# The SSD stage's sample-state product as one F32R pass over 96 stacked rows, with the first sequence's product moved to a later place in its group

## The chip, the core and the metric

The kernel runs on one core of a Trainium2 chip. The metric is device microseconds of one execution, as the median of several runs. One further execution was taken with the hardware profiler; all rows below come from it.

## The reference, cut to what is computed

One inference step of a decoder with two layers. Layer 0 is gated retention, layer 1 a gated Mamba-2 mixer (SSD); each is `x + Mixer(RMSNorm(x))`, and a final RMSNorm follows. The same weights serve a prompt (1 sequence of 1024 positions, zero states) and samples (8 sequences of 8 positions, each with states of its own). D is 1024, the SSD layer has 32 heads in 8 groups of 4, head dimension 64, state dimension 128. The part that the change touches is the new state of each sample sequence:

```python
def step(s, inp):                      # one chunk; a sample sequence is one chunk of 8 positions
    qc, kc, vc, lac = inp
    cum = jnp.cumsum(lac, axis=1)
    ...
    tail = jnp.exp(cum[:, -1:, :] - cum)
    s_new = jnp.exp(cum[:, -1, :])[..., None, None] * s \
            + jnp.einsum('bjhd,bjh,bjhe->bhde', kc, tail, vc)
    return s_new, intra + cross
```

For one group of 4 heads and one sequence, `kc` is 8 positions x 128 (the same for the 4 heads), and `vc` with its tail factor is 8 positions x 256 (4 heads of 64). The kernel holds the 64 positions of all 8 sequences on 64 partitions, and takes one sequence by setting the rows of the others to zero.

## The kernel before

**Stages.** The program runs a stage for the retention layer's input product and retention (to about 840 us), the retention output product (to about 1045), then the SSD stage `phase_ssd`: its input product for group 0 with the step sizes (to about 1157), 8 groups (to about 1924), and last the output product with the final norm. The change lies in `phase_ssd` alone.

**The engines' programs.** Each engine has its own instruction stream, written out by hand; the order in the code is the order on the engine. Streams meet only by semaphores. `q[name]` is a count; `held(eng, q[...], n, passed)` is a wait for it, `wait_ge` too.

**A group.** `group(g, ...)` runs over the chunks c = 0 to 7 of the prompt (128 positions each), and beside each chunk the streams project a part of group g+1: `unit(g+1, S)` on TensorE, three for each chunk (S = 3c, 3c+1, 3c+2), 24 in all. A unit is 24 F32R matmuls (8 slices of D, times three passes: high by high, high by low, low by high) of 128x128 by 272 columns. Its result is evacuated by ACT (`project` and `evacuate`), and two units later the same PSUM slot is used again. After four units one tile of 128 channels is complete: ACT's first tap of the convolution (L1802), DVE's three taps (L2177), tanh on ACT, finish on DVE (L2184 to L2189). Weights are split into high and low by ACT (L1775) and DVE (L2167). In group 7 (`more=False`) nothing is projected.

**TensorE in chunk c** (`group`, L1634): turn the next chunk's keys and values; for c = 1 sequence 0's `sample`; unit 3c; products with the state (L1654, L1658); scores of the next chunk; unit 3c+1; outputs (L1630), squares (L1609); for c = 0 turn the samples' tokens; unit 3c+2; and for c >= 1 `sample(g, c)`.

**sample(g, c)** (L1612) is: wait for the state, wait that DVE has taken the previous product (`sb_add`; there is one PSUM buffer `sb_ps`), two products of the old state with the sample's 8 queries (L1621), wait for `b_own`, and the product in question (L1624), stationary `bm[:, s, :]`, moving `vts`, both F32 with 128 rows, of which 64 to 127 are set to zero once at the start by two memsets on GpSimd (L2148, L2149).

**What feeds it.** ACT's `by_tokens(g, NCH)` in chunk 0 copies the turned keys to `btoks` and values to `xtoks`; GpSimd's `decayed_values(g, NCH)` (L2063) writes `vts`. ACT's `own(g, c)` (L1888) writes `bm` as `btoks` times a column that is 1 for the rows of sequence c and 0 for others: own(g, 0) in chunk 0 behind by_tokens, own(g, c) at the start of chunk c.

**What takes it.** GpSimd computes `s_mid`, the old state times its decay (L2127), DVE's `sample_state(g, c)` (L2258) adds the product and writes `s_out` (at the start of chunk c+1, behind the state's sum L2278), and ACT's `store_sample` (L1883) issues the DMA. SP's `load_state(g, c+2)` waits for s_mid and the product of sequence c.

**DVE in chunk c** (`group`, L2261): `chunk_mask` of the next chunk (L2216, L2218); a part of the projection; the state's sum (L2278) and sample_state(g, c-1); `decay_scores` of the next chunk (L2230, behind ACT's `decay`, L1847 and L1849); a part of the projection, which in chunk 1 is the three taps of tile 0; `outputs` (L2240, L2244, L2250); in chunk 0 mask and decay_scores for the samples; a part of the projection.

**ACT in chunk c** (`group`, L1900): own; by_tokens of the next chunk (L1840, L1841); a part of the projection; decay, exp_sums (L1863); a part of the projection; sums and the store; in chunk 0 by_tokens and own(g, 0); a part of the projection; square (L1871); in chunk 0 decay and exp_sums of the samples.

Of the kernel before, what the change touches and what calls it, by code (L numbers as in the profile page):

```python
# [5 lines left out]
F32 = mybir.dt.float32  # L6
# [4 lines left out]
P = 128  # L11
# [25 lines left out]
B = 8  # L37
# [3 lines left out]
def shape_constants():  # L41
# [36 lines left out]
        "seqcol_twice": (i[:, None] % NS // DS == np.arange(DB)[None, :]).astype(f),  # L78
        "seqcol": (t[:, None] // DS == np.arange(DB)[None, :]).astype(f),
# [1206 lines left out]
def phase_ssd(nc, sb, ps, sem, A, O, block0, xn_dram, last_group, params, rows_dram, dtail, lnb, etot, etot_s, g_dram, ss_dram, weights, next_tile, stale):  # L1286
# [11 lines left out]
    with ExitStack() as ctx:  # L1298
# [11 lines left out]
        seqcol = sb(ctx, "s_seqcol", [NS, DB], F32)  # L1310
        cr = sb(ctx, "s_cr", [P, SL, SHG, P], F32)
        s_in = sb(ctx, "s_sin", [P, 2, SHG, SHD], F32)
        with ExitStack() as temps:
# [17 lines left out]
        sb(ctx, "room_tok", [P, 6 * W], F32)  # L1331
        bm = sb(ctx, "s_bm", [P, 2, P], F32)
        vt, vts = sb(ctx, "s_vt", [P, 2, SHG, SHD], F32), sb(ctx, "s_vts", [P, SHG, SHD], F32)
        dec, decs = sb(ctx, "s_dec", [P, 2, SHG, P], F32), sb(ctx, "s_decs", [NS, SHG, NS], F32)
# [25 lines left out]
                 "sb_add", "b_own",  # L1360
# [9 lines left out]
        OWN = NS // DB  # L1370

# [68 lines left out]
        with nc.Block() as block:  # L1440
            @block.sync
            def _(sp):
# [95 lines left out]
                for dst, name in ((least_s, "least_s"), (seqcol, "seqcol")):  # L1538
                    sp.dma_start(dst[:], A[name]).then_inc(consts, 16)
# [30 lines left out]
            def _(pe):  # L1570
# [41 lines left out]
                def sample(g, c, par, more):  # L1612

                    s = c % 2
                    state = state_arrived(pe, g, c, more)
                    held(pe, q["sb_add"], 8 * g + c + B, passed)
                    if c == 0:
                        pe.wait_ge(q["yd"], 9 * g + B)
                    own = slice(SEQ + c * OWN, SEQ + (c + 1) * OWN)
                    for k in range(NX):  # L1620
                        nc.tensor.matmul(xs_ps[:, k, c * OWN:(c + 1) * OWN], state[:, 2 * k:2 * k + 2, :].rearrange(  # L1621
                            "p h n -> p (h n)"), zb[par][:, 1, own], start=True, stop=True)
                    held(pe, q["b_own"], 8 * g + c + 1 + B, passed)
                    nc.tensor.matmul(sb_ps[:, 0:W], bm[:, s, :], vts[:, :, :].rearrange("p h n -> p (h n)"),  # L1624
                                     start=True, stop=True).then_inc(q["sb_mm"], 1)
# [8 lines left out]
                def group(g, par, first=False, more=True):  # L1634
                    for c in range(NCH):
# [8 lines left out]
                        if c == 1:  # L1644
                            held(pe, q["vt"], prep(g, NCH) + 1 + B, passed)
                            sample(g, 0, par, more)
# [27 lines left out]
                        if c == 0:  # L1674
                            turn(g, NCH, par)
                        if more:
                            unit(g + 1, 3 * c + 2)
# [81 lines left out]
                pe.wait_ge(zeroed, 4)  # L1759
# [11 lines left out]
            def _(act):  # L1771
# [113 lines left out]
                def own(g, c):  # L1885

                    act.wait_ge(q["sb_mm"], 8 * g + c - 1 + B)
                    nc.scalar.activation(bm[0:NS, c % 2, :], btoks[:, :], ACT.Copy,  # L1888
                                         scale=seqcol[:, c:c + 1]).then_inc(q["b_own"], 1)
# [10 lines left out]
                def group(g, par, first=False, more=True, beyond=True):  # L1900
                    for c in range(NCH):
                        following = c + 1 < NCH or more
                        g1, c1 = after(g, c)
                        if c:
                            own(g, c)
# [22 lines left out]
                        if c:  # L1928
                            take_sums(g, c - 1)
                            store_sample(g, c - 1)  # L1930
                        elif not first:
                            take_sums(g - 1, NCH)
                        if c == 0:
                            by_tokens(g, NCH)
                            act.wait_ge(q["tok"], prep(g, NCH) + 1 + B)
                            own(g, 0)
                        if more:
                            project(g + 1, 3 * c + 2, 1 - par, beyond)
                        square(g, c)
                        if c == 0:  # L1940
                            decay(g, NCH, decs)
                            exp_sums(g, NCH, ers, crws)
                    if not more:
                        conv_rows_out(NCH - 1)
# [82 lines left out]
                act.wait_ge(zeroed, 4)  # L2027
# [20 lines left out]
            def _(pool):  # L2048
# [99 lines left out]
                nc.gpsimd.memset(bm[NS:P, :, :], 0.0).then_inc(zeroed, 1)  # L2148
                nc.gpsimd.memset(vts[NS:P, :, :], 0.0).then_inc(zeroed, 1)  # L2149
                pool.wait_ge(zeroed, 4)  # L2150
# [13 lines left out]
            def _(dve):  # L2164
# [87 lines left out]

                def sample_state(g, c):
                    s = c % 2
                    dve.wait_ge(q["sb_mm"], 8 * g + c + 1 + B)
                    dve.wait_ge(q["s_mid"], 8 * g + c + 1 + B)
                    dve.wait_ge(q[f"stored{s}"], 16 * (4 * g + c // 2) + B)
                    nc.vector.tensor_tensor(s_out[:, s, :, :], s_mid[:, :, :],  # L2258
                                            sb_ps[:, 0:W].rearrange("p (h n) -> p h n", h=SHG), ALU.add).then_inc(q["sb_add"], 1)

                def group(g, par, more=True, beyond=True):  # L2261
                    for c in range(NCH):
# [11 lines left out]
                        else:  # L2274
# [4 lines left out]
                            sample_state(g, c - 1)  # L2279
# [7 lines left out]
                        outputs(g, c, par)  # L2287
                        if c == 0:
# [4 lines left out]
                        if c + 1 < NCH and more:  # L2293
                            project(g + 1, 3 * c + 2, 1 - par, beyond)
                    if not more:
# [86 lines left out]
                dve.wait_ge(zeroed, 4)  # L2382
# [625 lines left out]
```

## Time and profile before

| | |
|---|---|
| Median of 3 runs | 2134.49 us (2130.1 to 2136.75) |
| Profiled execution | 2127.67 us, of it span 2125.9 us |
| TensorE matmul busy | 2027.8 us, 14070 records |
| DVE, ACT, GpSimd busy | 1296.3, 889.3, 383.9 us |
| Granted TensorE clock, mean | 0.977 of 2.4 GHz |

The span runs from the first to the last instruction of the profile, in microseconds. A duration is that of one record; neighbours on an engine overlap by part of it, so the distance from start to start is shorter than the duration. An F32 matmul leaves two records, an F32R one leaves one. The granted clock is a share of 2.4 GHz; 0.5 is the other level, 1.2 GHz. "Idle before" is how long the engine had nothing to do ahead of an instruction, with what released it.

### The profile page before, as it was taken

What the parts mean: (1) busy time and instruction counts of PE and PEld (TensorE: products, weight loads), DVE (VectorE), ACT (ScalarE), POOL (GpSimd) and SP (SyncE); (2) the same over time, 40 slices, a digit from 0 to 9 for tenths busy, and PEclk for the clock granted to TensorE, in tenths of its full rate; (3) what the DMA queues carried; (4) which work ended last, traced back from release to release, by engine and by line L of the source; (5) the groups of instructions that cost most, each with busy time, mean ns of one, the idle gap of its engine ahead of it and who ended that gap; (6) DMA issues with size and microseconds to landing.
All of it is one profiled execution on the core that took longest, in us unless ns stands there. A gap on an engine that the chain in (4) does not pass through costs nothing. (4 is left out here: it accounts for less than half of the span.)

```text
span 2125.9 us, 40735 instructions
## 1 busy us (share of the span) xinstructions
PE 2027.8 (95%) x14070; PEld 1851.6 (87%) x14070; DVE 1296.3 (61%) x1929; ACT 889.3 (42%) x1947; POOL 383.9 (18%) x554
## 2 busy tenths in 40 slices
PE   6999999999899997999889999999999999978998
PEld 6999999999778776788789999999999999956887
DVE  7755899776466577233234757675767676685422
ACT  6321212232344455233344555454555555466331
POOL 0200000000122221000001424342434333350000
PEclk9999999999999998999999999999999999988999
DMA  4433333432698798243522333333333333285331
GB/s 135 134 104 102 93 102 103 113 106 77 206 294 278 255 322 292 80 145 114 173 53 58 90 95 83 87 83 86 89 91 93 96 81 87 66 256 153 119 123 40
DMA packets 386858, 274.10 MB, mean 129 GB/s; under 512 B 117608, under 2 KB 342600, under 8 KB 386600
## 3 DMA queue, kind: packets, MB, share of 16 engines
q1 hardware_dynamic: 338806, 242.77, 38.9%
q10 hardware_dynamic: 47850, 28.76, 4.5%
q8 instruction: 112, 1.84, 0.4%
q14 instruction: 90, 0.74, 0.1%
HBM read 184.59 MB, written 86.88 MB: 128 GB/s over the span
## 5 line engine op out<-in xcount | busy, mean ns | idle before, releaser
L1586 PE MATMUL p3acc_ps<-xn2hi,p3whi 128*128 128x272 f32 x1536 | 463.4, 302 | 6.2 <-ACT p3mid L1790 3.7
L1586 PE MATMUL p3acc_ps<-xn2lo,p3whi 128*128 128x272 f32 x1536 | 446.6, 291 | 0.0
L1586 PE MATMUL p3acc_ps<-xn2hi,p3wlo 128*128 128x272 f32 x1536 | 446.2, 291 | 0.0
L269 PE MATMUL p1ps<-x1hi,w1hi 128*128 128x272 f32 x1288 | 372.9, 290 | 3.1 <-issue 2.6
L269 PE MATMUL p1ps<-x1hi,w1lo 128*128 128x272 f32 x1288 | 372.6, 289 | 0.0
L269 PE MATMUL p1ps<-x1lo,w1hi 128*128 128x272 f32 x1288 | 371.7, 289 | 0.0
L1586 PEld LDWEIGHTS p3acc_ps<-xn2hi,p3whi 128*128 128x128 f32 x1536 | 293.2, 191 | 15.9 <-issue 15.4
L1586 PEld LDWEIGHTS p3acc_ps<-xn2lo,p3whi 128*128 128x128 f32 x1536 | 293.5, 191 | 0.2
L1586 PEld LDWEIGHTS p3acc_ps<-xn2hi,p3wlo 128*128 128x128 f32 x1536 | 293.0, 191 | 0.0
L269 PEld LDWEIGHTS p1ps<-x1hi,w1hi 128*128 128x128 f32 x1288 | 243.2, 189 | 3.5 <-issue 3.5
L269 PEld LDWEIGHTS p1ps<-x1hi,w1lo 128*128 128x128 f32 x1288 | 243.6, 189 | 0.0
L269 PEld LDWEIGHTS p1ps<-x1lo,w1hi 128*128 128x128 f32 x1288 | 243.2, 189 | 0.0
L2177 DVE SCALAR_TENSOR_TENSOR p3zb<-p3mid,params,p3zb 128x1112 f32<-128x1112 f32 x96 | 138.2, 1440 | 33.2 <-ACT p3zb L1802 19.6
L419 ACT ACTIVATE y1sums<-p1ps 128x544 f32<-128x544 f32 x23 | 14.4, 625 | 261.4 <-PE p1ps L269 255.8
L2072 POOL TENSOR_TENSOR s_gn<-s_yd,p3zb 128x256 f32<-128x256 f32 (+1 forms) x72 | 66.9, 929 | 304.1 <-DVE s_yd L2250 284.6
L1790 ACT ACTIVATE p3mid<-p3acc_ps 128x272 f32<-128x272 f32 x96 | 38.2, 397 | 138.6 <-PE p3acc_ps L1586 137.5
L1184 POOL MEMSET r_vlo<- 64x512 f32 x1 | 0.5, 521 | 480.6 <-POOLq L195 480.6
L2873 DVE TENSOR_TENSOR p4h<-p4h,p4acc 128x1024 f32<-128x1024 f32 (+1 forms) x9 | 11.0, 1220 | 118.9 <-PE p4acc L2734 104.1
L2734 PE MATMUL p2acc<-w2hi,p2ghi 128*128 128x512 f32 x256 | 80.8, 397 | 2.5 <-DVE p2glo L2848 2.5
L2734 PE MATMUL p4acc<-w4hi,p4ghi 128*128 128x512 f32 x256 | 79.8, 393 | 3.5 <-DVE p4glo L2848 3.5
L2734 PE MATMUL p2acc<-w2lo,p2ghi 128*128 128x512 f32 x256 | 79.8, 393 | 0.0
L2734 PE MATMUL p2acc<-w2hi,p2glo 128*128 128x512 f32 x256 | 79.7, 393 | 0.0
(330 smaller groups left out, 4274.2 us busy)
## 6 DMA issues: line engine op xcount, KB each, us to landing
w1raw<-in_ret_w_in SPq DMA_DIRECT2D x48, 512.0 KB, 5.0
p3raw<-in_ssm_w_in SPq DMA_DIRECT2D x48, 512.0 KB, 4.4
ret_vg<-y1out SPq DMA_DIRECT2D x32, 512.0 KB, 3.2
r_vg<-ret_vg SPq DMA_DIRECT2D x32, 512.0 KB, 5.2
r_sin<-in_state_ret SPq DMA_DIRECT2D x32, 512.0 KB, 6.3
out_ret_sample<-r_sout ACTq DMA_DIRECT2D x32, 512.0 KB, 6.8
s_cr<-sums SPq DMA_DIRECT2D x64, 256.0 KB, 3.4
ret_qk<-y1out SPq DMA_DIRECT2D x16, 512.0 KB, 3.7
```

The lines of the kernel that those rows point to most:

```text
L269: last = nc.tensor.matmul(bank[:, 2 * at + i, 0:HB], w[s][:, idx, k, :], x[:, idx, k, i * HB:(i + 1) * HB], start=(k == 0 and j == 0), sto ...
L419: nc.scalar.activation(s1, slot(0), ACT.Copy).then_inc(s1_done, 1)
L1184: nc.gpsimd.memset(vlo[NS:P, :].bitcast(F32), 0.0).then_inc(zeroed, 1)
L1586: last = nc.tensor.matmul(pr_ps[:, n % 2, 0:TB], wt[:, j % 2, k, :], x[:, k, b * TB:(b + 1) * TB], start=(k == 0 and i == 0), stop=(k == K ...
L1790: last = nc.scalar.activation(mid[:, j % 2, TAP - 1 + b * TB:TAP - 1 + (b + 1) * TB], src, ACT.Copy)
L2072: nc.gpsimd.tensor_tensor(gn[:, slot(c), :, 0:width(c)], yd[:, :, 0:width(c)], zb[par][:, ZS:NT6, cols(c)], ALU.mult).then_inc(q["gated"], 1)
L2177: nc.vector.scalar_tensor_tensor(zb[par][:, j, 0:PW], mid[:, j % 2, w:w + PW], params[:, bass.ds(channel(G, j), 1), w], zb[par][:, j, 0:PW ...
L2734: last = nc.tensor.matmul(acc[0:r, t % 2, cols], x[:, t % 2, k, 0:r], wt[:, k, cols], start=(k == 0 and j == 0), stop=(k == KI - 1 and j = ...
L2873: nc.vector.tensor_tensor(h[0:r, t % 2, :], h[0:r, t % 2, :], acc[0:r, t % 2, :], ALU.add).then_inc(added, 1)
```

## The change

- Keys and values of the samples are split into high (F32R) and low (the rest, F32R) and stacked over 96 partitions in three quarters of 32 rows, for two halves u of four sequences each: keys `bst[:, u]` = high, high, low; values `vst[:, u]` = high, low, high with the first two swapped for u = 1. One F32R matmul over 96 rows then sums high by high, high by low and low by high.
- ACT makes the high parts: `sample_keys_high(g)` (four copies of 32x128) and `sample_values_high(g)` (four of 32x256), at the end of chunk 0 behind exp_sums. DVE makes the low parts: `sample_keys_low(g)` and `sample_values_low(g)` (two subtractions each), at the end of chunk 0. Four counts are new: b_high, b_low, v_high, v_low.
- `own` reads `bst` (96 rows) instead of `btoks`; its column repeats every 32 rows. own(g, 0) moves from chunk 0 to the start of chunk 1, behind a wait for b_low.
- On TensorE sample(g, 0) moves from the start of chunk 1 to behind outputs(g, 1) and squares(g, 0), ahead of unit 5, with a wait for v_low in place of that for vt.
- On DVE sample_state(g, 0) moves from behind the state's sum in chunk 1 to behind outputs(g, 1). On ACT store_sample(g, 0) moves behind square(g, 1).
- The two memsets on GpSimd and the wait for them go.

```diff
@@ the constant and the tiles
+        "seqcol_four": (i[:, None] % (NS // 2) // DS == np.arange(DB)[None, :] % (DB // 2)).astype(f),
-        sb(ctx, "room_tok", [P, 6 * W], F32)
-        bm = sb(ctx, "s_bm", [P, 2, P], F32)
+        sb(ctx, "room_tok", [P, 3 * W], F32)
+        bst, bm = sb(ctx, "s_bst", [P, 2, P], F32R), sb(ctx, "s_bm", [P, 2, P], F32R)
+        vst = sb(ctx, "s_vst", [P, 2, W], F32R)
+        QUARTER, STACK = NS // 2, 3 * NS // 2
+        quarters = [slice(i * QUARTER, (i + 1) * QUARTER) for i in range(4)]
@@ TensorE
-                    nc.tensor.matmul(sb_ps[:, 0:W], bm[:, s, :], vts[:, :, :].rearrange("p h n -> p (h n)"),
+                    nc.tensor.matmul(sb_ps[:, 0:W], bm[0:STACK, s, :], vst[0:STACK, c // 4, :],
                                      start=True, stop=True).then_inc(q["sb_mm"], 1)
...
-                        if c == 1:
-                            held(pe, q["vt"], prep(g, NCH) + 1 + B, passed)
-                            sample(g, 0, par, more)
                         if more:
                             unit(g + 1, 3 * c)
...
                         if c == 0:
                             turn(g, NCH, par)
+                        if c == 1:
+                            held(pe, q["v_low"], g + 1 + B, passed)
+                            sample(g, 0, par, more)
                         if more:
                             unit(g + 1, 3 * c + 2)
@@ ACT
-                    nc.scalar.activation(bm[0:NS, c % 2, :], btoks[:, :], ACT.Copy,
-                                         scale=seqcol[:, c:c + 1]).then_inc(q["b_own"], 1)
+                    nc.scalar.activation(bm[0:STACK, c % 2, :], bst[0:STACK, c // 4, :], ACT.Copy,
+                                         scale=seqcol[0:STACK, c:c + 1]).then_inc(q["b_own"], 1)
+
+                def sample_keys_high(g):
+                    act.wait_ge(q["tok"], prep(g, NCH) + 1 + B)
+                    for u in range(2):
+                        for rows in quarters[0:2]:
+                            last = nc.scalar.activation(bst[rows, u, :], btoks[quarters[u], :], ACT.Copy)
+                    last.then_inc(q["b_high"], 1)
+
+                def sample_values_high(g):
+                    held(act, q["vt"], prep(g, NCH) + 1 + B, passed)
+                    for u in range(2):
+                        for rows in (quarters[u], quarters[2]):
+                            last = nc.scalar.activation(vst[rows, u, :], vts[quarters[u], :, :].rearrange("p h n -> p (h n)"),
+                                                        ACT.Copy)
+                    last.then_inc(q["v_high"], 1)
...
+                        if c == 1:
+                            held(act, q["b_low"], g + 1 + B, passed)
+                            own(g, 0)
                         if c:
                             own(g, c)
...
                             take_sums(g, c - 1)
-                            store_sample(g, c - 1)
+                            if c > 1:
+                                store_sample(g, c - 1)
...
                             by_tokens(g, NCH)
-                            act.wait_ge(q["tok"], prep(g, NCH) + 1 + B)
-                            own(g, 0)
...
                         square(g, c)
+                        if c == 1:
+                            store_sample(g, 0)
                         if c == 0:
                             decay(g, NCH, decs)
                             exp_sums(g, NCH, ers, crws)
+                            sample_keys_high(g)
+                            sample_values_high(g)
@@ GpSimd
-                nc.gpsimd.memset(bm[NS:P, :, :], 0.0).then_inc(zeroed, 1)
-                nc.gpsimd.memset(vts[NS:P, :, :], 0.0).then_inc(zeroed, 1)
-                pool.wait_ge(zeroed, 4)
@@ DVE
+                def sample_keys_low(g):
+                    held(dve, q["b_high"], g + 1 + B, passed)
+                    held(dve, q["b_own"], 8 * g + B, passed)
+                    for u, rows in enumerate(quarters[0:2]):
+                        last = nc.vector.tensor_tensor(bst[quarters[2], u, :], btoks[rows, :], bst[rows, u, :], ALU.subtract)
+                    last.then_inc(q["b_low"], 1)
+
+                def sample_values_low(g):
+                    held(dve, q["v_high"], g + 1 + B, passed)
+                    for u, rows in enumerate(quarters[0:2]):
+                        last = nc.vector.tensor_tensor(vst[quarters[1 - u], u, :], vts[rows, :, :].rearrange("p h n -> p (h n)"),
+                                                       vst[rows, u, :], ALU.subtract)
+                    last.then_inc(q["v_low"], 1)
...
-                            sample_state(g, c - 1)
+                            if c > 1:
+                                sample_state(g, c - 1)
...
                         outputs(g, c, par)
+                        if c == 1:
+                            sample_state(g, 0)
...
                         if c + 1 < NCH and more:
                             project(g + 1, 3 * c + 2, 1 - par, beyond)
+                        if c == 0:
+                            sample_keys_low(g)
+                            sample_values_low(g)
```

## Rows read from the trace of the kernel before

**Rows 1.** Busy table of the page: busy us, share of the span, instructions.

```profile
PE 2027.8 (95%) x14070; PEld 1851.6 (87%) x14070; DVE 1296.3 (61%) x1929; ACT 889.3 (42%) x1947; POOL 383.9 (18%) x554
```

**Rows 2.** Windows; columns: stretch, length, busy per engine, PEclk, DMA share, GB/s.

```profile
1269.00:1369.00 100.00, 100.00 (x808) 95.83 (x807) 68.47 (x114) 52.86 (x133) 38.36 (x54) 1.00 0.34 89
1864.00:1924.00 60.00, 40.09 (x241) 30.96 (x241) 44.43 (x90) 39.23 (x106) 28.50 (x41) 0.76 0.81 245
```

**Rows 3.** TensorE timeline, group 1, end of chunk 1: start, length, instruction.

```profile
1281.41 0.51 PE L1621 MATMUL s_ps<-p3zb,s_sin 128*128 128x8 f32 x4
1281.77 0.68 PE L1624 MATMUL s_ps<-s_vts,s_bm 128*128 128x256 f32 x2
1282.29 0.27 PE L1594 MATMUL s_ps<-s_ident,p3zb 128*128 128x128 f32 x1
...
1282.53 0.38 PE L1586 MATMUL p3acc_ps<-xn2hi,p3whi 128*128 128x272 f32 x1
1282.74 0.29 PE L1586 MATMUL p3acc_ps<-xn2lo,p3whi 128*128 128x272 f32 x1
1282.87 0.29 PE L1586 MATMUL p3acc_ps<-xn2hi,p3wlo 128*128 128x272 f32 x1
```

**Rows 4.** ACT timeline, group 1, from square(1, 0) into chunk 1.

```profile
1269.26 0.41 ACT L1871 ACTIVATE s_sq<-s_gn 128x256 f32<-128x256 f32 x1
1269.56 0.30 ACT L1847 ACTIVATE s_decs<-s_decs 64x128 f32<-64x128 f32 x1
1269.76 0.57 ACT L1849 ACTIVATE s_decs<-s_decs,lnb 64x64 f32<-64x64 f32 x2
...
1270.88 0.40 ACT L1888 ACTIVATE s_bm<-s_btoks,s_seqcol 64x128 f32<-64x128 f32 x1
...
1273.55 0.34 ACT L1792 ACTIVATE p3mid<-p3acc_ps 128x208 f32<-128x208 f32 x1 [1.84 <-PE p3acc_ps L1586]
```

**Rows 5.** DVE timeline, group 1, chunk 1.

```profile
1271.84 0.60 DVE L2216 SCALAR_TENSOR_TENSOR s_dec<-s_cr,lnb,s_least 128x128 f32<-128x128 f32 x2
...
1274.89 0.41 DVE L2258 TENSOR_TENSOR s_sout<-s_smid,s_ps 128x256 f32<-128x256 f32 x1
1277.10 0.69 DVE L2230 TENSOR_TENSOR s_dec<-s_dec,s_ps 128x512 f32<-128x512 f32 x1 [1.80 <-ACT s_dec L1849]
...
1283.35 0.42 DVE L2250 TENSOR_TENSOR s_yd<-s_yd,s_ps 128x256 f32<-128x256 f32 x1
```

**Rows 6.** Timelines of TensorE and DVE, the same place in groups 2, 3, 5.

```profile
1381.07 0.39 PE L1621 MATMUL s_ps<-p3zb,s_sin 128*128 128x8 f32 x3
1382.71 0.42 DVE L2250 TENSOR_TENSOR s_yd<-s_yd,s_ps 128x256 f32<-128x256 f32 x1
1485.80 0.28 PE L1621 MATMUL s_ps<-p3zb,s_sin 128*128 128x8 f32 x2
1685.10 0.28 PE L1621 MATMUL s_ps<-p3zb,s_sin 128*128 128x8 f32 x2
1686.28 0.42 DVE L2250 TENSOR_TENSOR s_yd<-s_yd,s_ps 128x256 f32<-128x256 f32 x1
```

**Rows 7.** TensorE timeline: three matmuls behind a pause; idle before, releaser.

```profile
79.53 0.56 PE L269 MATMUL p1ps<-x1hi,w1hi 128*128 128x272 f32 x1 [2.61 <-issue]
886.05 1.47 PE L2725 MATMUL p2acc<-p2stacked,p2pairs 128*64 128x512 f32 x3 [2.42 <-ACT p2stacked L2807]
1458.98 0.45 PE L1594 MATMUL s_ps<-s_ident,p3zb 128*128 128x128 f32 x1 [2.43 <-issue]
```

**Rows 8.** Windows right behind those three pauses, columns as in rows 2.

```profile
79.50:81.00 1.50, 1.47 (x6) 1.50 (x7) 1.47 (x3) 0.00 (x0) 0.00 (x0) 0.50 1.12 331
81.00:83.00 2.00, 2.00 (x13) 2.00 (x12) 2.00 (x4) 0.00 (x0) 0.00 (x0) 0.65 1.05 280
886.00:888.00 2.00, 1.95 (x5) 0.58 (x6) 0.01 (x1) 0.00 (x0) 0.00 (x0) 1.00 0.04 8
1459.00:1464.00 5.00, 5.00 (x23) 4.93 (x23) 0.99 (x4) 0.55 (x2) 0.97 (x2) 0.50 0.41 94
```

More of the change, by code:

```diff
@@ L1309, in phase_ssd @@
         least_s = sb(ctx, "s_least_s", [NS, NS], F32)
-        seqcol = sb(ctx, "s_seqcol", [NS, DB], F32)
+        seqcol = sb(ctx, "s_seqcol", [P, DB], F32)
         cr = sb(ctx, "s_cr", [P, SL, SHG, P], F32)
@@ L1359, in phase_ssd @@
                  "g_out0", "g_out1", "g_out2", "ss_out0", "ss_out1", "ss_out2", "st_mm", "st_dec", "st_add", "sb_mm", "s_mid",
-                 "sb_add", "b_own",
+                 "sb_add", "b_own", "b_high", "b_low", "v_high", "v_low",
                  "raw0", "raw1", "w_hi", "w_lo", "p_mm", "p_ev", "pre", "first", "tap", "taps", "tails", "tanh", "fin")
@@ L1537, in _ @@
                                  allow_slow_non_contiguous=True).then_inc(consts, 16)
-                for dst, name in ((least_s, "least_s"), (seqcol, "seqcol")):
+                for dst, name in ((least_s, "least_s"), (seqcol, "seqcol_four")):
                     sp.dma_start(dst[:], A[name]).then_inc(consts, 16)
@@ L1758, in _ @@
                 dma_wait(pe, consts, 4)
-                pe.wait_ge(zeroed, 4)
+                pe.wait_ge(zeroed, 2)
                 group(0, 0, first=True)
@@ L2026, in _ @@
                         sample_exponents()
-                act.wait_ge(zeroed, 4)
+                act.wait_ge(zeroed, 2)
                 steps_over(act)
@@ L2381, in _ @@
                 dma_wait(dve, consts, 4)
-                dve.wait_ge(zeroed, 4)
+                dve.wait_ge(zeroed, 2)
                 group(0, 0)
```

## The prediction

> **What bounds the kernel now.** I read the page's busy table first: TensorE has matmuls in flight for 95% of the span [rows 1]. Then busy time by windows: while one group of the SSD stage is computed and the next projected (groups 0 to 6, seven stretches of about 100 us), TensorE is busy for all of the 100 us at the full clock, DVE for 68 and ACT for 53. In the last group, which projects nothing, TensorE is busy 40 of 60 us at a mean clock of 0.76 [rows 2]. So a matmul made shorter in groups 0 to 6 pays in full, as long as no wait opens; in the last group TensorE waits for others already, and its shorter matmuls are worth about nothing. The third view is the timeline of one group around its chunks 0, 1 and 2, engine by engine, because the change moves work there and DVE and ACT are nearly full for some microseconds.
>
> **The product.** Each of the 64 products is an F32 matmul of 128x128 by 256 columns. In the TensorE timeline it starts at 1281.77 and what follows it at 1282.29: 0.52 us [rows 3]. As one F32R pass it is of the kind of the projection's matmuls (272 columns), which start 0.13 us apart in a row, and 0.21 us for the first one behind F32 work (1282.53 to 1282.74) [rows 3]. The new product stands behind F32 work each time. Bounds for the saving: 0.31 and 0.39; I take 0.35, the middle, since some of the 0.21 is the change of kind, which the transposes or the unit behind the old product paid too. 96 stacked rows instead of 128 change nothing that I count. In groups 0 to 6 that is 56 x 0.35 = 19.6 us, if nothing else moves.
>
> **What ACT gets.** Per group, four copies of 32x128 and four of 32x256 from SBUF behind exp_sums(g, NCH). The 64x128 Exp without a scale column takes 0.30 and the next instruction starts 0.20 behind it; the 256-wide square takes 0.41 and has the next 0.30 behind it [rows 4]; I take 0.31. Sum 4 x 0.20 + 4 x 0.31 = 2.04 us. own(g, 0) moves behind them (0.31); own over 96 rows costs what it did over 64, by its columns. In the trace ACT starts own(g, 1) at 1270.88, finishes by_tokens, and idles 1.84 us until unit 3's last matmul lets it evacuate at 1273.55 [rows 4]. Counting from square(g, 0) at X = 1269.26: the key copies are done at X+2.5, the value copies at X+3.76, both owns and by_tokens at X+4.8. Evacuation of unit 3 starts at X+4.78 instead of X+4.29: 0.49 late, because the idle 1.84 covers most. TensorE is not late by that: unit 3's result is wanted only by unit 5. What is late is decay(g, 2), hence DVE's decay_scores(g, 2), by the same 0.49. The small copies could also cost more than their neighbours show, as each carries its fixed part; at 0.31 for each of the eight the delay would be 0.93.
>
> The Trainium skill's page "VectorE: DVE Perf Modes", section "The TRN2 errata — SBUF-src ops pay a fixed extra latency per instruction", speaks against cutting work into pieces like these: it says a ScalarE instruction from SBUF pays a fixed latency each time, 224 cycles plus one per element at 1.2 GHz, which is 0.29 and 0.40 us. The durations in the rows agree; taken end to end by that page the eight copies would be an estimated 2.8 us and the total below 5 us higher, but the rows show neighbours overlapping by 0.1.
>
> **What DVE gets.** Four subtractions (two of 32x128, two of 32x256, at most the 0.41 of a 256-wide sum each, 0.34 apart) and two waits for ACT, at the end of chunk 0 [rows 5]. Queued behind them: chunk_mask(g, 2), S_now(g, 1), decay_scores(g, 2), taps, outputs(g, 1). Keys end by X+3.4, in time for ACT's own(g, 0); values wait for ACT until X+3.8 and end at X+4.5; chunk_mask then starts 1.9 us later than its X+2.58 (1271.84) and ends at X+5.4. ACT wants it only at X+7.3, and DVE waited for ACT before decay_scores(g, 2) at 1277.10 anyway [rows 5]. So these 1.9 us are hidden, down to the 0.49 above. The weights_low of chunk 0 stays ahead of the new work.
>
> **The step that isn't hidden.** sample(g, 1) on TensorE first waits for sb_add of sequence 0, as sb_ps is one buffer. Now DVE's sample_state(g, 0) stands right behind S_now(g, 1), at 1274.89 [rows 5], some 6 us before TensorE wants it. After the change product 0 comes behind outputs(g, 1) and squares, sample_state(g, 0) behind DVE's outputs(g, 1), and ahead of that are the three taps, which start at the end of decay_scores (1277.10 + 0.69) and last until the outputs, whose last instruction ends at 1283.35 + 0.42 = 1283.77 [rows 5]. TensorE has only unit 5 between product 0 and sample(g, 1), and it reached sample(g, 1) at 1281.41 [rows 3]. New start: 1283.77 + 0.49 + 0.33 (sample_state, overlapped) + 0.07 (release) = 1284.66, so sample(g, 1) is 3.25 us later, and product 0's own saving is lost in the wait. The same sum for group 2 (1383.13 against 1381.07) gives 2.95 and for group 5 (1686.70 against 1685.10) 2.5 [rows 6]. Groups 1 and 3 run the same code of the loop, so do 2 and 4; 0 and 6 stand outside it as 5 does. Sum of seven: 2 x 3.25 + 2 x 2.95 + 3 x 2.5 = 19.9 us. Against it stand seven products each in seven groups, 49 x 0.35 = 17.2. Net +2.7 us. Each pause of TensorE is the shift plus product 0's 0.35: 2.85 to 3.6 us.
>
> **The clock.** Pauses of that size cost more than themselves here. After 2.43 us idle at 1458.98 (the end of the loop's body, between groups 2 and 3) TensorE ran at 0.5, which is 1.2 GHz, for 5 us. After 2.42 us at 886.05 it stayed at 1.0, and after 2.61 us at 79.53 it fell to 0.5 too [rows 7, 8]. The price: from sample(2, 1) at 1381.07 to sample(3, 1) at 1485.80 are 104.73 us, from sample(1, 1) to sample(2, 1) 99.66; the excess 5.07 is 2.43 idle and 2.64 of slow clock [rows 3, 6]. The fall at 79.53 was shorter: by the two windows behind it (0.50 over 1.5 us, a mean of 0.65 over 2) some 2.9 us at the low level, which loses 1.45 [rows 8]. I take 2.2 us a fall, and six of seven pauses: +13.2. All seven pauses are longer than the three quoted.
>
> **The rest.** SP: load_state(g, 2) waits for product 0 and so moves some 7.5 us later, and load_weights(g+1, 3), load_chunk and the stores of chunk 1 behind it; the weights loaded there are wanted at unit 9 and the state at the end of chunk 2, over 12 us later, so nothing is charged. ACT's DMA for sequence 0's store is issued later in the same chunk; its buffer is used again in chunk 3. Removing two memsets on GpSimd, before the first group, where it waits for others, is nothing, and so is the larger constant. SBUF use is unchanged. **The last group** has no units and no taps: sample(7, 1) waits for outputs(7, 1), and the copies lie on its chain. I charge +1.5 us (0 to 3), less than half of one such pause.
>
> **Sum** against the profiled execution, 2127.67 us (span 2125.9): 19.9 - 17.2 + 13.2 + 1.5 = +17.4, 2145.1 us. The median of the runs, 2134.49, is 6.8 above that execution, and I shift from the median: 2151.9 us.
>
> **Rivals.** *A, the forecast*: the pause opens in chunk 1 and the clock falls. Its own range: the saving 0.31 to 0.39 is 2 us either way, ACT's copies -3 to +3, falls between 3 at 1.45 and 7 at 2.64 are 4.4 to 18.5, the last group 1.5 either way; not all at one end together: 2141 to 2160. Chance 0.62.
> *B, the clock holds*: as at 886.05. Then +2.7 + 1.5 = +4.2, 2138.7 us. For it: one of three pauses left the clock up, and TensorE is dense on both sides. Against it: these pauses are longer. Chance 0.2.
> *C, the other side*: the result of product 0 is taken before TensorE comes for it, so that the savings stand: -19.6 + 1.5, 2116.4 us. It needs DVE to reach sample_state(g, 0) 2.85 to 3.6 us earlier than I have it, for instance if taps don't stand ahead of it in that chunk. Its point is where pause and fall together cost a group 2.8 us (7 x 2.8 = 19.6); the pauses alone come to 3.2 on average (2.8 + 0.35). Against it: the order of the rows and of the code. Chance 0.13.
> *D, the change doesn't do what it says for TensorE*: a lone F32R matmul between F32 ones costs about what the F32 one did, because its weight load and the change of kind stand open. Then no 17.2: 2169 us. Against it: the 0.21 above. Chance 0.05.
>
> **How the numbers follow.** 2151.9 us is A. The range 2132 to 2160 holds A up to its own upper end and B, and leaves out C and D. A measurement of this kernel can tell about 0.3%, 6.4 us. Faster by more than that is C, 0.13. Within it is B and the low edge of A, 0.22. Slower is most of A and D, 0.65.
>
> **What would show it.** In the timeline of the changed kernel, sample(g, 1) should have an idle time of 2.7 to 3.6 us ahead of it, put down to DVE's sample_state line, seven times, with a granted clock of 0.5 behind most of them. The product should be 0.13 to 0.21 us from start to start, one record instead of two. ACT should show no idle time before the evacuation of unit 3, and DVE a wait for the value copies. If no idle stands before sample(g, 1), the sum of DVE's chain is wrong, and the time is C's. If the idle is there with the clock at 1.0, it is B. If ACT's copies take well over 2 us, every term of the chain grows.

## The result and the profile after

The changed kernel takes 2156.86 us (median of four runs, 2153.95 to 2165.29); beside it the kernel before took 2132.3 (four runs, 2126.93 to 2136.75). The ratio is 1.0136, with a 95% interval of 1.0113 to 1.0159: slower, clear of noise, by less than 2%. (The ratios and their intervals are estimates beside the medians, not the medians' quotient, which here is 1.0115.) The profiled execution of after took 2155.83 us, its span is 2154.1, at a mean clock of 0.971; that of before 2127.67, 2125.9 and 0.977. I explain the difference of the spans, 28.2 us.

The TensorE line of the page's busy table, which answers to rows 1, has 64 records less (one for each product), and 7.6 us less busy time in a span that is 28.2 longer, so TensorE idles 35.8 us more:

```profile
PE 2020.2 (94%) x14006; PEld 1849.8 (86%) x14006; DVE 1311.7 (61%) x1961; ACT 911.8 (42%) x2011; POOL 379.4 (18%) x552
```

Of that, 27.5 us stand in one place per group. The waits of TensorE in groups 0 to 6, summed by instruction and releaser (columns: total, times, longest), have one line that before hasn't, the first of these two (the second is the end of the loop's body, 2.4 us before):

```profile
PE s_ps L1625 <- DVE s_sout L2294: 27.5, 7, 4.1
PE s_ps L1598 <- issue: 2.6, 1, 2.6
```

L1625 holds sample's state matmuls, L2294 the sum in sample_state. The TensorE timeline at sample(g, 1) in groups 1 and 6, and what follows in group 1 (answers to rows 3 and 6):

```profile
1283.16 0.29 PE L1590 MATMUL p3acc_ps<-xn2hi,p3wlo 128*128 128x272 f32 x1
1287.51 0.58 PE L1625 MATMUL s_ps<-p3zb,s_sin 128*128 128x8 f32 x4 [4.06 <-DVE s_sout L2294]
1287.95 0.37 PE L1628 MATMUL s_ps<-s_vst,s_bm 96*128 96x256 f32 x1
1288.15 0.29 PE L1598 MATMUL s_ps<-s_ident,p3zb 128*128 128x128 f32 x1
...
1288.89 0.43 PE L1590 MATMUL p3acc_ps<-xn2lo,p3whi 128*128 128x272 f32 x1
1289.12 0.43 PE L1590 MATMUL p3acc_ps<-xn2hi,p3wlo 128*128 128x272 f32 x1
...
1808.66 0.99 PE L1625 MATMUL s_ps<-p3zb,s_sin 128*128 128x8 f32 x4 [3.58 <-DVE s_sout L2294]
```

Unit 5 ends, TensorE idles 4.06 us (in the seven groups 3.58 to 4.06), and behind the pause the unit's matmuls are 0.23 us apart where they were 0.13 before it. Windows show the clock of that stretch (before, the same group was at 1.00 throughout [rows 2]):

```profile
1280.00:1283.00 3.00, 3.00 (x25) 3.00 (x25) 2.39 (x3) 1.59 (x6) 0.00 (x0) 1.00 0.30 65
1289.00:1291.00 2.00, 2.00 (x11) 2.00 (x10) 2.00 (x3) 0.67 (x3) 1.11 (x3) 0.50 0.61 166
```

ACT's timeline of group 1, from square(1, 0) on (answers to rows 4):

```profile
1271.44 0.41 ACT L1875 ACTIVATE s_sq<-s_gn 128x256 f32<-128x256 f32 x1
...
1273.07 1.27 ACT L1899 ACTIVATE s_bst<-s_btoks 32x128 fp32r<-32x128 f32 x4
1274.37 1.70 ACT L1906 ACTIVATE s_vst<-s_vts 32x256 fp32r<-32x256 f32 x4
1276.09 0.69 ACT L1892 ACTIVATE s_bm<-s_bst,s_seqcol 96x128 fp32r<-96x128 f32 x2
...
1277.11 0.33 ACT L1796 ACTIVATE p3mid<-p3acc_ps 128x208 f32<-128x208 f32 x1
```

The eight copies take from 1273.07 to 1276.09, 3.02 us, and the evacuation of unit 3 (L1796) follows with no idle time. DVE's timeline from there to the step that TensorE waits for (answers to rows 5):

```profile
1274.67 0.58 DVE L2279 TENSOR_TENSOR s_bst<-s_btoks,s_bst 32x128 fp32r<-32x128 f32 x2 [0.57 <-ACT s_bst L1899]
1276.21 0.84 DVE L2285 TENSOR_TENSOR s_vst<-s_vts,s_vst 32x256 fp32r<-32x256 f32 x2 [0.96 <-ACT s_vst L1906]
...
1280.36 0.69 DVE L2252 TENSOR_TENSOR s_dec<-s_dec,s_ps 128x512 f32<-128x512 f32 x1 [1.56 <-ACT s_dec L1853]
1280.96 1.37 DVE L2199 SCALAR_TENSOR_TENSOR p3zb<-p3mid,params,p3zb 128x1112 f32<-128x1112 f32 x1
...
1286.61 0.42 DVE L2272 TENSOR_TENSOR s_yd<-s_yd,s_ps 128x256 f32<-128x256 f32 x1
1286.95 0.41 DVE L2294 TENSOR_TENSOR s_sout<-s_smid,s_ps 128x256 f32<-128x256 f32 x1
```

decay_scores(1, 2) (L2252), the taps from 1280.96 on, the outputs, and only then L2294, which ends 0.15 us before TensorE starts.

**The account.** I count from X, the start of square(g, 0), in each group. sample(g, 1) started at X + 12.15 in every group before; after, at X + 15.84, 16.07, 16.07, 16.05, 16.05, 15.89, 15.59. The seven shifts sum to 26.5 us. From sample(g, 1) to sample(g, 2) before took 12.33 us; a chunk at full clock takes 12.02 after (the product's saving of 0.31), but these seven took 13.61 to 15.15, 15.7 us above 12.02 together, nearly all of it the slow clock (experiment 4). Against that stand 49 savings of 0.31, 15.2. Sum: 26.5 + 15.7 - 15.2 = +27.0; the two traces have from X of group 0 to X of group 7 699.49 and 725.49 us, +26.0. The last group, from X to the next stage's first matmul, went from 56.64 to 60.81, +4.2, and the stretch ahead of the groups, whose code is untouched, was 2.1 shorter in this execution; from the next stage on the two are within 0.1.

### The profile page after: what moved, and what is told of

Read it like the earlier page. It is cut to its first block and busy times, and to the rows that moved or that the text cites. A ratio compares the mean times of both kernels' runs of the same rounds, so it can differ in the third digit from the quotient of the medians.

```text
span 2154.1 us, 40753 instructions
## 1 busy us (share of the span) xinstructions
PE 2020.2 (94%) x14006; PEld 1849.8 (86%) x14006; DVE 1311.7 (61%) x1961; ACT 911.8 (42%) x2011; POOL 379.4 (18%) x552
## 5 line engine op out<-in xcount | busy, mean ns | idle before, releaser
L2097 POOL TENSOR_TENSOR s_gn<-s_yd,p3zb 128x256 f32<-128x256 f32 (+1 forms) x72 | 60.5, 841 | 306.1 <-DVE s_yd L2272 288.2
```

What stands on the lines that cost most here:

```text
L2097: nc.gpsimd.tensor_tensor(gn[:, slot(c), :, 0:width(c)], yd[:, :, 0:width(c)], zb[par][:, ZS:NT6, cols(c)], ALU.mult).then_inc(q["gated"], 1)
```

## The experiments

The kernel before was run beside each; its medians were 2130.07 us (the runs of 1, 2, 3 and 5), 2129.83 (4, 6, 7) and 2129.01 (8, 9), and ratios are against those.

**1. The result taken early.** The changed kernel with one step of DVE moved:

```diff
@@ DVE, group(g, par), chunk c
                             decay_scores(g1, c1, dec[:, c1 % 2, :, :])
+                        if c == 1:
+                            sample_state(g, 0)
                         if more:
                             project(g + 1, 3 * c + 1, 1 - par, beyond)
...
                         outputs(g, c, par)
-                        if c == 1:
-                            sample_state(g, 0)
```

> The changed kernel with one move on DVE: sample_state(g, 0) stands behind decay_scores(g, 2) and ahead of the three taps, instead of behind outputs(g, 1). Theory (the pause before sample(g, 1), and the clock that falls behind it, are the whole loss): no idle time stands before sample(g, 1) any more, the 26.5 us of shifts and the 15.7 us of slow clock read from the changed kernel's trace go, and the time is about 2115 us, 17 below the kernel before. Rival (the eight ACT copies, four DVE subtractions and their waits are the loss, wherever sequence 0's result is taken): the time stays at 2150 or more. Second rival (one F32R pass among F32 matmuls costs TensorE): no gain from the move beyond the pause itself, 2130.

Measured: 2114.71 us, ratio 0.9941 (0.9921 to 0.9961). DVE's timeline has the sum ahead of the taps:

```profile
1268.40 0.69 DVE L2252 TENSOR_TENSOR s_dec<-s_dec,s_ps 128x512 f32<-128x512 f32 x1 [1.55 <-ACT s_dec L1853]
1269.00 0.41 DVE L2294 TENSOR_TENSOR s_sout<-s_smid,s_ps 128x256 f32<-128x256 f32 x1
1269.33 1.37 DVE L2199 SCALAR_TENSOR_TENSOR p3zb<-p3mid,params,p3zb 128x1112 f32<-128x1112 f32 x1
```

In groups 0 to 6 no wait for L2294 is left, and 1160 to 1800 us, the groups nearly whole, run at a mean clock of 1.00 (rounded: one fall is left in them, at the end of the loop's body, where it stands in before too):

```profile
1160.00:1800.00 640.00, 636.47 (x5180) 613.60 (x5179) 464.31 (x772) 361.08 (x912) 253.69 (x355) 1.00 0.35 90
```

So the place of this one DVE step is worth 42 us against after, more than the whole loss of the change. This version beats both kernels. DVE has done no less work; it does 0.33 us of it some 6 us earlier.

**2. Halfway.** As in 1, but sample_state(g, 0) between the taps and the outputs:

```diff
-                        outputs(g, c, par)
                         if c == 1:
                             sample_state(g, 0)
+                        outputs(g, c, par)
```

> The changed kernel with sample_state(g, 0) on DVE between the taps and outputs(g, 1). Theory: DVE's four instructions of outputs last 1.45 us from the first start to the end, so each pause shrinks from 3.9 to some 2.4 us, 10 us in seven groups. If the clock still falls behind pauses of this length (as after 2.43 and 2.61 us in the trace of before) the time is about 2147; if it holds (as after 2.42 us once) it is 2131. Rival (the copies are the loss, not the pause): no change from 2157.

Measured: 2140.65 us, ratio 1.0052 (1.0032 to 1.0073), between the two cases. The pauses are 2.40, 2.62, 2.60, 2.61, 2.60, 2.44 and 2.13 us, sum 17.4. Behind five of them the next chunk took 13.58 to 13.65 us, behind those of groups 2 and 5 12.09: there the clock stayed. Pauses in groups 1 and 2, and windows behind them:

```profile
1282.51 0.58 PE L1625 MATMUL s_ps<-p3zb,s_sin 128*128 128x8 f32 x4 [2.62 <-DVE s_sout L2294]
1384.03 0.58 PE L1625 MATMUL s_ps<-p3zb,s_sin 128*128 128x8 f32 x4 [2.60 <-DVE s_sout L2294]
```

```profile
1284.00:1286.00 2.00, 2.00 (x11) 2.00 (x11) 2.00 (x4) 0.94 (x3) 1.91 (x3) 0.50 0.03 8
1386.00:1388.00 2.00, 2.00 (x18) 2.00 (x17) 2.00 (x2) 1.19 (x4) 2.00 (x3) 1.00 0.02 6
```

The chain acts step by step: the four instructions of outputs taken out of it shorten each pause by 1.44 us (17.4 against 27.5, over seven). And pauses of the same length cost nothing more in two groups and 1.5 us in five.

**3. The moves alone.** The kernel before with the change's order and none of its copies: product 0 stays F32, on 64 rows.

```diff
@@ TensorE, group: sample(g, 0) one unit later
                         if c == 0:
                             turn(g, NCH, par)
+                        if c == 1:
+                            held(pe, q["vt"], prep(g, NCH) + 1 + B, passed)
+                            sample(g, 0, par, more)
@@ DVE, group: sample_state(g, 0) behind outputs(g, 1)
                         outputs(g, c, par)
+                        if c == 1:
+                            sample_state(g, 0)
```

(with own(g, 0) and store_sample(g, 0) on ACT moved as in the change.)

> The kernel before with the moves alone: sample(g, 0) behind squares(g, 0), own(g, 0) at the start of chunk 1, sample_state(g, 0) behind outputs(g, 1), store_sample(g, 0) behind square(g, 1). The product stays F32 over 128 rows; no copies, no subtractions. Theory: pauses of 2.1 to 2.9 us before sample(g, 1), 17 us in all, and a fall of the clock behind most, 0 to 15 us: 2149 to 2164. Rival (F32R product or copies are the loss): 2132, no change.

Measured: 2140.47 us, ratio 1.0056 (1.004 to 1.0071); my range missed it. The pauses are 0.94, 1.81, 1.52, 1.81, 1.52, 1.04 and 1.04 us, 9.7 in all, where I had 2 to 3 each. ACT's timeline shows why; square(g, 0), then unit 3's evacuation:

```profile
1264.38 0.41 ACT L1871 ACTIVATE s_sq<-s_gn 128x256 f32<-128x256 f32 x1
...
1267.79 0.34 ACT L1792 ACTIVATE p3mid<-p3acc_ps 128x208 f32<-128x208 f32 x1 [0.66 <-PE p3acc_ps L1586]
```

It stands at X + 3.41, where before it was at X + 4.29 [rows 4]: with product 0 out of the way TensorE ends unit 3 some 0.9 us earlier, and ACT, which has time, follows. In the changed kernel it stands at X + 5.67. Group 1's pause is 1.81 us here and 4.06 in the changed kernel. Of the difference, 0.30 is that TensorE arrives earlier behind the shorter F32R product 0 (sample(1, 1) could start at X + 12.31 here, at X + 12.01 there), and 1.95 are the copies'.

**4. TensorE kept at work.** The changed kernel with needless matmuls into the transposes' PSUM tile, ahead of sample(g, 1):

```diff
+                            if c == 1 and more:
+                                held(pe, q["tok"], prep(g, 2) + 1 + B, passed)
+                                for _ in range(16):
+                                    nc.tensor.matmul(t_ps[:, 0:P], ones[:, :], ident[:, :], start=True, stop=True)
                             sample(g, c, par, more)
```

> The changed kernel with 16 needless F32 matmuls (128x128 by 128 columns, constants as operands, into a PSUM tile that is free there) on TensorE before sample(g, 1) of groups 0 to 6. They fill some 3.4 of the 3.6 to 4.1 us of each pause. Theory (the pause costs twice, once as itself and once by the clock that falls behind it): the granted clock behind sample(g, 1) stays at 1.0, sample(g, 1) starts when it did, and the time falls by about the 15.7 us that the clock took, to 2141. Rival (what follows the pause is slow for another reason, not the clock): no change, 2157, or slower by what the matmuls add.

Measured: 2144.1 us, ratio 1.0069 (1.0048 to 1.009). TensorE's timeline in group 1:

```profile
1276.93 3.73 PE L1688 MATMUL s_ps<-s_ident,s_ones 128*128 128x128 f32 x32
1281.16 0.58 PE L1625 MATMUL s_ps<-p3zb,s_sin 128*128 128x8 f32 x4 [0.49 <-DVE s_sout L2298]
```

```profile
1284.00:1290.00 6.00, 6.00 (x53) 5.77 (x51) 3.26 (x6) 2.47 (x8) 1.45 (x3) 1.00 0.70 185
```

sample(1, 1) still starts at X + 16.07, but behind it 1284 to 1290 us run at 1.00, and each of the seven chunks took 12.09. The shift is the wait's and unchanged; the other part is the clock's: 12.8 us of median, and 15.2 by the traces (from X of group 0 to X of group 7, 725.49 us became 710.34). The pause and its consequence are two prices.

**5. Order and product apart.** Experiment 3 with sample_state(g, 0) ahead of the taps, as in 1.

```diff
@@ against experiment 3: DVE
                             decay_scores(g1, c1, dec[:, c1 % 2, :, :])
+                        if c == 1:
+                            sample_state(g, 0)
...
-                        if c == 1:
-                            sample_state(g, 0)
```

> As the kernel with the moves alone, still F32, but sample_state(g, 0) ahead of the taps. Theory: no pause, so no change from the kernel before, 2132, within 3 us; against the same order with the F32R product it is 15 to 17 us slower, 0.31 us for each product of groups 0 to 6. Rival (the later place of the product costs by itself): over 2140.

Measured: 2130.12 us, ratio 0.9998 (0.9976 to 1.002). The later product costs nothing where its result is taken in time. Experiment 1 differs from this one by the F32R product and its copies: 2130.12 - 2114.71 = 15.4 us, 15.7 by the traces from X of group 0 to X of group 7. That this is near the expected 49 x 0.31 = 15.2 is partly luck. With no pause product 0 saves too (sample(g, 1) starts at X + 11.85 instead of X + 12.15), which makes 56 x 0.31 = 17.4; but in groups 1 to 5 the chunk from sample(g, 1) to sample(g, 2) took 12.22 to 12.83 us in experiment 1 instead of 12.01, 2.8 together. Of these, 0.7 are waits of TensorE for DVE's outputs at L1655, in two groups; the rest is open.

**6. More copies.** The changed kernel with four more 32x256 copies a group, into a spare tile:

```diff
+                    for u in range(2):
+                        for rows in (quarters[u], quarters[2]):
+                            nc.scalar.activation(spare[rows, u, :], vts[quarters[u], :, :].rearrange("p h n -> p (h n)"),
+                                                 ACT.Copy)
                     for u in range(2):
                         for rows in (quarters[u], quarters[2]):
                             last = nc.scalar.activation(vst
```

> The changed kernel with four more value copies on ACT in each group (32x256, to a spare tile, ahead of the real ones). In its trace one takes 0.43 us from start to start. Theory (ACT's copies stand in the chain that ends at sample_state(g, 0), one for one once the idle time before unit 3's evacuation is used up): each pause grows by 1.7 us, 12 us in seven groups, and the last group by up to 1.7: 2169 to 2171. Rival (the end of the chain is DVE's own taps and outputs, started by something else): under 2160.

Measured: 2175.88 us, ratio 1.0206 (1.016 to 1.0252). The copies and TensorE's waits:

```profile
1278.89 1.70 ACT L1907 ACTIVATE s_spare<-s_vts 32x256 fp32r<-32x256 f32 x4
1280.60 1.70 ACT L1911 ACTIVATE s_vst<-s_vts 32x256 fp32r<-32x256 f32 x4
```

```profile
PE s_ps L1626 <- DVE s_sout L2299: 39.2, 7, 5.8
```

1.71 us more on ACT gave pauses longer by 11.7 / 7 = 1.67 us: ACT's copies lie on the chain with no slack left. The total went over my expectation by 5 us; the chunks behind the longer pauses lost 18.5 us to the clock instead of 15.7, which explains some 3 of it.

**7. What a copy costs.** The changed kernel with four series of six 32x128 or 64x128 copies on ACT behind its end, each into its own slot of a spare tile:

```diff
+                for k, pairs in enumerate((((0, 32, 0),) * 6, ((0, 32, 0), (0, 32, 32)) * 3, ((0, 32, 0), (32, 32, 32)) * 3,
+                                           ((0, 64, 0),) * 6)):
+                    for i, (src, n, dst) in enumerate(pairs):
+                        last = nc.scalar.activation(spare[dst:dst + n, i, :], btoks[src:src + n, :], ACT.Copy)
```

> The changed kernel with four series of six copies at the end of ACT's part of the SSD stage, 128 columns each: rows 0-31 to rows 0-31; rows 0-31 to rows 0-31 and 32-63 in turn; rows 0-31 and 32-63 in turn to the same; rows 0-63 to rows 0-63. Only the spacing within a series is read. If instructions overlap as long as neither side changes its rows, the first and the last series are some 0.20 us apart and the other two 0.31; if 32 rows are what hinders it, the first three are at 0.31; if the F32R output hinders it, all four.

Measured, from ACT's timeline (two neighbours of the first, of the second and of the fourth series):

```profile
1956.06 0.29 ACT L2074 ACTIVATE s_spare<-s_btoks 32x128 fp32r<-32x128 f32 x1
1956.26 0.29 ACT L2074 ACTIVATE s_spare<-s_btoks 32x128 fp32r<-32x128 f32 x1
...
1957.50 0.31 ACT L2074 ACTIVATE s_spare<-s_btoks 32x128 fp32r<-32x128 f32 x1
1957.82 0.31 ACT L2074 ACTIVATE s_spare<-s_btoks 32x128 fp32r<-32x128 f32 x1
...
1961.47 0.29 ACT L2074 ACTIVATE s_spare<-s_btoks 64x128 fp32r<-64x128 f32 x1
1961.67 0.29 ACT L2074 ACTIVATE s_spare<-s_btoks 64x128 fp32r<-64x128 f32 x1
```

0.20 us apart on the same rows, 0.32 where the destination's rows change in turn, 0.32 where the source's change with them, and 0.20 for 64 rows. It is not the size of a piece that takes the overlap away, it is the change of rows.

**8. Source or destination.** Five more series, at the same place:

```diff
+                wide = spare[:, :, :].rearrange("p k (j n) -> p (k j) n", j=2)
+                for k in range(2):
+                    for i in range(6):
+                        src = (i % 2) * 32 * k
+                        last = nc.scalar.activation(wide[0:32, i, :], btoks[src:src + 32, :], ACT.Copy)
...
+                for k, apart in enumerate((0, 32, 64)):
+                    for i in range(3):
+                        dst = (i % 2) * apart
+                        last = nc.scalar.activation(spare[dst:dst + 32, i, :], vts[0:32, :, :].rearrange("p h n -> p (h n)"),
+                                                    ACT.Copy)
```

> The changed kernel with five series of scalar-engine copies behind its end: six of 32x128 with source and destination on rows 0-31; six of 32x128 to rows 0-31 whose source is rows 0-31 and 32-63 in turn; three of 32x256 on rows 0-31; three of 32x256 whose destination is rows 0-31 and 32-63 in turn; three whose destination is rows 0-31 and 64-95 in turn. The probe before showed 0.20 us from start to start with nothing changed and 0.32 with the destination in turn, with or without the source. Theory 1, the destination decides: 0.20 and 0.20 for the first two series, 0.31 for the third, about 0.43 for the last two. Theory 2, any change of rows decides: 0.20, 0.32, 0.31, 0.43, 0.43. Rival, 256 columns never overlap: 0.43 in the third series too.

Measured: 0.20; 0.32; 0.31; 0.43; 0.43 us. Theory 2 holds: a change of the source's rows alone is enough. From the second, third and fourth series:

```profile
1955.90 0.31 ACT L2075 ACTIVATE s_spare<-s_btoks 32x128 fp32r<-32x128 f32 x1
1956.22 0.31 ACT L2075 ACTIVATE s_spare<-s_btoks 32x128 fp32r<-32x128 f32 x1
...
1957.84 0.40 ACT L2081 ACTIVATE s_spare<-s_vts 32x256 fp32r<-32x256 f32 x1
1958.14 0.40 ACT L2081 ACTIVATE s_spare<-s_vts 32x256 fp32r<-32x256 f32 x1
...
1959.00 0.41 ACT L2081 ACTIVATE s_spare<-s_vts 32x256 fp32r<-32x256 f32 x1
1959.43 0.41 ACT L2081 ACTIVATE s_spare<-s_vts 32x256 fp32r<-32x256 f32 x1
```

**9. The same copies in another order,** neighbours into the same rows:

```diff
@@ sample_keys_high
-                    for u in range(2):
-                        for rows in quarters[0:2]:
+                    for u, rows in ((0, quarters[0]), (1, quarters[0]), (1, quarters[1]), (0, quarters[1])):
@@ sample_values_high
-                    for u in range(2):
-                        for rows in (quarters[u], quarters[2]):
+                    for u, rows in ((0, quarters[0]), (0, quarters[2]), (1, quarters[2]), (1, quarters[1])):
```

> The changed kernel with the same eight copies in another order: the key copies so that the two into rows 0-31 and the two into rows 32-63 stand next to each other, the value copies so that the two into rows 64-95 do. If the destination decides whether two copies overlap, three of the eight steps shrink by 0.11 us, ACT's evacuation of unit 3 ends 0.34 earlier, the pauses ahead of sample(g,1) shrink from 4.0 to about 3.7 us and the time from 2156.9 to about 2154 (seven times 0.34; the clock still falls in all seven). If a change of the source decides as well, only the step without one shrinks and the time stays within 1 us of the changed kernel's, 2156.

Measured: 2157.83 us, ratio 1.0131 (1.0101 to 1.0161), the changed kernel's. The copies still take 1.27 and 1.70 us, the waits of TensorE on L1625 are 27.5 again. Between any two neighbours source or destination still changes (I had counted one pair without a change in the expectation; there is none), so this agrees with 8. In a stack of three pieces made from two halves no two copies of the keys, and no two of the values, have both source and destination rows in common; at most the step from the last key copy to the first value copy could go without a change.

## Why the prediction was right and wrong

The direction and the mechanism were right: the idle time stands before sample(g, 1), seven times, put down to sample_state's line, with the clock at 0.5 behind it. The pauses were longer than forecast, 3.58 to 4.06 us for 2.85 to 3.6, and the sum was too small: +17.4 us against +28.2 between the profiled executions, and +17.4 against +24.6 between the medians. The median 2156.86 lies in the stated 2132 to 2160, but as a share of the kernel before beside it the loss is 1.36%, which on the forecast's 2134.49 is 2163.5, above that range. The step that failed is the price of ACT's eight copies, 2.04 us for a measured 3.02. By the steps:

**What ACT gets** failed first. I took 0.20 and 0.31 from one start to the next, from neighbours that work on the same rows, and had 2.04 us; measured 3.02, which is 0.32 and 0.43 each, and by experiments 7 and 8 it is the change of rows that adds 0.12. Unit 3's evacuation came at X + 5.67 in all seven groups instead of X + 4.78; before it was X + 4.29 in all seven. So it is 1.38 us late where I had 0.49. The Trainium skill's estimate that I had set aside ("VectorE: DVE Perf Modes", "The TRN2 errata — SBUF-src ops pay a fixed extra latency per instruction", 2.8 us end to end) was nearer than my rows; on the same rows the trace contradicts it (0.20), on changing ones it agrees within 0.03 us per copy. (The forecast puts the total by that estimate "below 5 us higher"; seven times the 0.76 us between 2.8 and 2.04 is 5.3.) ACT's timeline of before had the row that I passed over, exp_sums(1, 2) on rows 0-63 and then 64-127: two instructions in 0.82 us with no overlap, and the next starts 0.85 behind the first:

```profile
1276.97 0.82 ACT L1863 ACTIVATE s_er<-s_cr 64x256 f32<-64x256 f32 x2
1277.82 0.40 ACT L1790 ACTIVATE p3mid<-p3acc_ps 128x272 f32<-128x272 f32 x1
```

**The shift** was 26.5 us, not 19.9. The copies explain nearly all of it: 0.89 us more delay than forecast in each of seven groups is 6.2 of the missing 6.6. Carrying each group's old time forward was no mistake in the sum: with 1.38 in place of 0.49 it gives 26.1. Single groups are off that by up to some 0.3 us. In groups 1 and 5 this stands at ACT's first tap behind the evacuation (L1802, after L1806), ahead of which ACT idles, by the profile without waiting for another engine. These are its rows in groups 1 and 5, of the kernel before and then of the changed one:

```profile
1274.86 1.32 ACT L1802 ACTIVATE p3zb<-p3mid,params 128x1112 f32<-128x1112 f32 x1 [0.84 <-ACT p3mid L1793]
1677.98 1.32 ACT L1802 ACTIVATE p3zb<-p3mid,params 128x1112 f32<-128x1112 f32 x1 [0.28 <-ACT p3mid L1793]
...
1278.12 1.32 ACT L1806 ACTIVATE p3zb<-p3mid,params 128x1112 f32<-128x1112 f32 x1 [0.56 <-ACT p3mid L1797]
1695.42 1.32 ACT L1806 ACTIVATE p3zb<-p3mid,params 128x1112 f32<-128x1112 f32 x1 [0.58 <-ACT p3mid L1797]
```

This idle time shrank by 0.28 us in group 1, whose shift is 3.92 for a forecast 3.25, and grew by 0.30 in group 5, with 3.73 for 2.5. Why it changed is open. From decay_scores(g, 2) to the last output of group 1 6.25 us pass in both traces. Experiment 3's expectation failed otherwise: it kept unit 3's evacuation where it was, but with product 0 gone from the start of the chunk its releaser, TensorE, came 0.88 us earlier, and so did all that follows.

**The product** saved 0.31, my lower bound, and not 0.35: 15.2 us, not 17.2. It is one record and 0.20 us from start to start before the transposes. I had taken off 0.04 of the 0.21 of the row for a change of kind; nothing of it came off.

**The clock** cost 15.7, against 13.2: seven falls instead of six, at 2.24 us each, against my 2.2. (Experiment 4 gives 15.2 back; a chunk behind sample(g, 1) takes 12.09 there, not 12.02.)

**The last group** cost +4.2 instead of +1.5. In it both waits are bare:

```profile
1899.08 0.82 PE L1625 MATMUL s_ps<-p3zb,s_sin 128*128 128x8 f32 x4 [2.04 <-DVE s_vst L2285]
...
1903.70 0.99 PE L1625 MATMUL s_ps<-p3zb,s_sin 128*128 128x8 f32 x4 [3.39 <-DVE s_sout L2294]
```

Without a unit before product 0, TensorE waits 2.04 us for the value copies and 3.39 for sample_state; I had charged half of one pause for both. Experiment 1 leaves 1.7 and 2.4 of them.

The missing parts are thus 6.6 (shift), 2.0 (product), 2.5 (clock) and 2.7 (last group), 13.8; less the 1.0 by which the account above is over, and the 2.1 of the untouched stretch, they give 10.7 of the 10.8 us between forecast and measurement.

**The rivals.** C did not come about in the changed kernel. Experiment 1 makes its condition true and gives 2114.7 where C had 2116.4. That close a hit is partly luck: against the kernel before it is -15.4 us where C had -18.1. B is refuted for pauses of 3.6 us and more; D by 15.4 us between experiments 1 and 5. Left open: why the clock held behind two of the seven pauses in experiment 2, since I found no row that separates them from the other five; the 2 us by which experiment 6 is over what its longer pauses and the clock explain; and the 2.8 us in experiment 1's chunks.

## What to carry to other kernels

When a producer is moved later, move its consumer on the other engine to the first place where the result exists, not behind whatever that engine does next: one 0.33 us step behind the taps cost 42 us. Where one buffer is shared by consecutive products, the step that frees it is on TensorE's path even if nobody wants its value. Work out anew when the releaser itself comes (experiment 3), and price small pieces by neighbours that change rows in the same way.

## What the runs showed of the hardware

**ACT copies on changing rows don't overlap.** From start to start: 32x128 0.20 us on the same rows, 0.32 if source or destination rows change; 32x256 0.31 and 0.43. A copy lasts 0.29 to 0.31 and 0.40 to 0.41.

**The clock behind a pause of TensorE,** groups 0 to 6. Pauses of 3.58 to 4.06 us: the clock fell in seven of seven, for 1.6 to 3.1 us each. Pauses of 2.13 to 2.62 us: in five of seven, with no order by length (it held after 2.60 and 2.44, and fell after 2.13). Pauses of 0.94 to 1.81 us (experiment 3): once in seven, after 1.52. Idle times of 0.27 to 0.49 us (experiment 4, six groups): never. So in this dense work a pause of 3.6 to 4.1 us cost itself and 2.2 us more on average, one of 2.1 to 2.6 us itself and 1.1 more (five falls of 1.5 in seven).

**F32 and F32R.** The 256-column product took 0.52 us from start to start as F32 (two records) and 0.20 as F32R (one record).
